# First stage of a fused attention and convolution block: value tiles one key step later, other order of loads, low parts and first key products

**Trace summary.** One profiled execution on the slowest core, in us unless ns is written; L12 is line 12 of the kernel. 1 busy time (PEld: TensorE's weight loads), 2 busy tenths in 40 slices (PEclk: granted clock), 3 DMA queues, 4 the chain that ended last, 5 costly groups with the idle time before them and its releaser, 6 DMA issues. The chain is left out here.

```text
span 482.8 us, 7901 instructions; the slowest of 8 cores (478.0 to 482.8 us)
## 1 busy us (share of the span) xinstructions
PE 456.4 (95%) x3148; PEld 418.2 (87%) x3148; DVE 333.6 (69%) x480; ACT 240.5 (50%) x424; POOL 131.1 (27%) x100
## 2 busy tenths in 40 slices
PE   6599999999999999999999999999999999998792
PEld 2598889889789889989988988998998999998792
DVE  1656667479879578597677858855758357999844
ACT  2634564337635425544454562552357238688532
POOL 0310421010520111151111133111102226998522
PEclk9999999999999999999999999999999999999897
DMA  7999971135194020348120039302009485875301
GB/s 196 327 333 342 287 255 44 45 130 175 48 305 172 1 87 1 126 152 291 45 87 2 1 130 302 135 1 88 1 3 327 174 301 198 254 240 190 126 1 43
DMA packets 20920, 72.04 MB, mean 149 GB/s; under 512 B 2706, under 2 KB 4114, under 8 KB 20756
## 3 DMA queue, kind: packets, MB, share of 16 engines
q1 hardware_dynamic: 20884, 71.54, 44.3%
HBM read 71.01 MB, written 0.52 MB: 148 GB/s over the span
## 5 line engine op out<-in xcount | busy, mean ns | idle before, releaser
L353 PE MATMUL keep_ps<-at_wv_hi,at_h_hi 128*128 128x256 f32 x320 | 92.0, 288 | 0.0
L353 PE MATMUL keep_ps<-at_wv_lo,at_h_hi 128*128 128x256 f32 x320 | 90.4, 282 | 0.0
L353 PE MATMUL keep_ps<-at_wv_hi,at_h_lo 128*128 128x256 f32 x320 | 90.4, 282 | 0.0
L863 DVE TENSOR_REDUCE at_peak<-keep_ps 79x1 f32<-79x1280 f32 x32 | 47.4, 1485 | 52.5 <-PE keep_ps L393 52.5
L662 ACT ACTIVATE at_prob<-keep_ps,at_peak 79x1280 f32<-79x1280 f32 x32 | 42.4, 1326 | 79.0 <-DVE at_peak L863 43.5
L353 PEld LDWEIGHTS keep_ps<-at_wv_hi,at_h_lo 128*128 128x128 f32 x320 | 61.6, 193 | 0.0
L353 PEld LDWEIGHTS keep_ps<-at_wv_hi,at_h_hi 128*128 128x128 f32 x320 | 60.9, 190 | 0.3
L353 PEld LDWEIGHTS keep_ps<-at_wv_lo,at_h_hi 128*128 128x128 f32 x320 | 60.7, 190 | 0.0
L795 POOL TENSOR_SCALAR at_prob<-at_prob,at_weight 79x1280 f32<-79x1280 f32 x16 | 21.3, 1334 | 142.3 <-DVE at_weight L872 142.0
L344 PE MATMUL keep_ps<-at_h_hi,at_wk_hi 128*128 128x512 f32 (+1 forms) x192 | 49.9, 369 | 6.9 <-issue 4.5
L344 PE MATMUL keep_ps<-at_h_lo,at_wk_hi 128*128 128x512 f32 (+1 forms) x192 | 48.7, 363 | 0.0
(11 more groups left out here) (199 smaller groups left out, 846.1 us busy)
## 6 DMA issues: line engine op xcount, KB each, us to landing
cf_unit<-in_w_f SPq DMA_DIRECT2D x40, 512.0 KB, 4.8
at_unit<-in_mod_t SPq DMA_DIRECT2D x32, 512.0 KB, 6.9
at_unit<-in_w_f SPq DMA_DIRECT2D x16, 512.0 KB, 4.2
sx_x<-in_x_t SPq DMA_DIRECT2D x8, 640.0 KB, 15.7
at_kv_raw<-in_w_k SPq DMA_DIRECT2D x8, 512.0 KB, 8.4
at_kv_raw<-in_w_v SPq DMA_DIRECT2D x8, 512.0 KB, 4.2
at_unit<-in_w_scale SPq DMA_DIRECT2D x6, 512.0 KB, 16.1
at_unit<-in_w_shift SPq DMA_DIRECT2D x4, 512.0 KB, 16.0
```

What stands on the lines that cost most here:

```text
L353: last = nc.tensor.matmul(out, h[:, kt, tok], w[:, kt // 4, cols], start=(kt == 0 and part == 0), stop=(kt == KT - 1 and part == 2))
L863: nc.vector.tensor_reduce(peak[0:QROWS, s:s + 1], score_banks(g, s), AX.X, ALU.max, negate=True).then_inc(peak_done, 1)
```

**Starting point.**

- time, median of 3 runs: 485.36 us (482.35 to 544.04)
- profiled execution: 484.88 us, span 482.8 us (core 5)
- TensorE busy: 456.4 us (95%)
- VectorE busy: 333.6 us (69%)
- ScalarE busy: 240.5 us (50%)
- GpSimd busy: 131.1 us (27%)
- DMA: 72.04 MB, mean 149 GB/s
- mean granted TensorE clock, dies 0 and 1: 0.989, 0.989

**Reference program.**

```python
# layer 0 (layer 1 is a Conformer convolution of the same width)
shift, scale, gate = split(silu(c) @ mod_w[0] + mod_b[0], 3)
h = x * (1 + scale) + shift                # 1024 tokens x 1024 channels
hc = ctx * (1 + cscale) + cshift           # 256 context tokens, from silu(c_ctx)
w_q, w_k, w_v, w_z = split(attn_w_in[0])
q, k = rope(h @ w_q), rope(h @ w_k)        # 8 heads, 2 maps of 64
kc, vc = hc @ w_k, hc @ w_v
a = softmax(q1 k1) - lam * softmax(q2 k2)  # keys: tokens and context
y = (rms_norm(a @ v) * silu(h @ w_z)) @ w_out
x = layer_norm(ALPHA * x + gate * y)
```

**Patch.** The load of the first half of the value weights goes behind the token tile of `kt` 1, that of the second half behind the token tile of `kt` 4 (before: ahead of the token tiles 1 and 3), and ScalarE splits them after tiles 1 and 4 (before: 0 and 2). VectorE makes the low part of tile 0 ahead of the row sums of tile 1, and that of tile 1 behind the row sums of tile 2 but ahead of its modulation (before: behind the modulation of the next tile, as all others still are). In the first key step the order is high by high, low weights by high tokens, high weights by low tokens, and each waits only for its own operand. The value step of `kt` follows the key step of `kt + 1`; the last two follow the last key step.

```diff
@@ SyncE
             load_unit(("first", kt, 0))
-            if kt in (1, 3):
-                load_kv(("v", 0, kt // 2))
             if kt >= XS:
                 sp.wait_ge(h_done, 2 * (kt - XS) + 2)
             sp.dma_start(x_in_place[:, kt, :], io["x_t"][kt]).then_inc(x_in[kt % XS], 16)
+            if kt in (1, 4):
+                load_kv(("v", 0, kt // 4))
@@ TensorE, key_step
-            for part, (wt, hs) in enumerate(((wk_hi, h_hi), (wk_hi, h_lo), (wk_lo, h_hi))):
+            for part, (wt, hs) in enumerate(((wk_hi, h_hi), (wk_hi, h_lo), (wk_lo, h_hi)) if h > 0 or kt > 0 else
+                                            ((wk_hi, h_hi), (wk_lo, h_hi), (wk_hi, h_lo))):
+                if h == 0 and kt == 0 and part > 0:
+                    pe.wait_ge(*((kv_lo, 1) if part == 1 else (h_lo_done, 1)))
@@ TensorE, first stage
-        for kt in range(KT):
-            pe.wait_ge(h_hi_done, kt + 1)
-            pe.wait_ge(h_lo_done, kt + 1)
-            if kt == 0:
-                pe.wait_ge(kv_lo, 1)
-            last = key_step(kt)
-            if kt == KT - 1:
-                last.then_inc(k_ready, 1)
-            if kt + 2 < KT:
-                pe.wait_ge(mod_ready, 2 * kt + 3)
-                scale(kt + 2)
+        def step_values(kt):
             if kt == 0:
                 pe.wait_ge(row_done, 2)
             if kt % 4 == 0:
                 pe.wait_ge(kv_lo, kt // 4 + 2)
             for tile in range(VHALF - 1):
                 value_step(kt, tile, ps[:, value_banks[tile], 0:PAIR])
+
+        for kt in range(KT):
+            pe.wait_ge(h_hi_done, kt + 1)
+            if kt > 0:
+                pe.wait_ge(h_lo_done, kt + 1)
+            last = key_step(kt)
+            if kt == KT - 1:
+                last.then_inc(k_ready, 1)
+            if kt + 2 < KT:
+                pe.wait_ge(mod_ready, 2 * kt + 3)
+                scale(kt + 2)
+            if kt > 0:
+                step_values(kt - 1)
+        step_values(KT - 1)
@@ ScalarE
-            if kt in (0, 2):
-                split_high(("v", 0, kt // 2))
+            if kt in (1, 4):
+                split_high(("v", 0, kt // 4))
@@ VectorE (LOW_FIRST is (2,))
         for kt in range(KT):
+            if kt == 1:
+                split_low(0)
             wait_unit(dve, ("first", kt, 0))
...
+            if kt in LOW_FIRST:
+                split_low(kt - 1)
             dve.wait_ge(scale_sums, kt + 1)
...
-            if kt > 0:
+            if kt > 1 and kt not in LOW_FIRST:
                 split_low(kt - 1)
         split_low(KT - 1)
```

More of the change, by code:

```diff
@@ L62 @@
 UNIT_RING, EARLY_RING = 5, 5
+LOW_FIRST = (2,)
 EARLY_MODS = (MOD_PER_SLOT, MOD_PER_SLOT + 1)
@@ L516, in on_tensor @@
         scale(1)
+        def step_values(kt):
+            if kt == 0:
+                pe.wait_ge(row_done, 2)
+            if kt % 4 == 0:
+                pe.wait_ge(kv_lo, kt // 4 + 2)
+            for tile in range(VHALF - 1):
+                value_step(kt, tile, ps[:, value_banks[tile], 0:PAIR])
         for kt in range(KT):
             pe.wait_ge(h_hi_done, kt + 1)
-            pe.wait_ge(h_lo_done, kt + 1)
-            if kt == 0:
-                pe.wait_ge(kv_lo, 1)
+            if kt > 0:
+                pe.wait_ge(h_lo_done, kt + 1)
             last = key_step(kt)
```

**Forecast.** TensorE was taken to bound the kernel (95% busy), but not in the first stage, where it waits for a low part. -2.8 - 1.4 + 1.5 = -2.7 us gave 482.7 us, from 479.5 to 486.2, in 8 of 10.

**Outcome.** Run time went up by 0.85%.

The changed kernel takes 488.48 us (median of 5 runs, 487.78 to 489.17). The ratio is 1.0085, with a 95% interval of 1.0068 to 1.0103: the kernel is slower, by 4.2 us in the medians and by 4.1 us by the ratio, which is an estimate of its own and need not be the quotient of two medians. The profiled execution took 487.88 us; its slowest core is core 4, with a span of 485.8 us where core 5 had 482.8 before. TensorE is busy for 458.8 us (456.4 before). DMA bytes are the same (72.04 MB).

A forecast was written before the change was run, and what follows sets the result against it.

The forecast's parts named there:

- lead at the third key step: First stage: third key step near 36.8 us instead of 39.6, so 2.8 us won and kept from there on.
- full rate earlier: Early products: less idle time may bring TensorE to full rate earlier, worth up to 3 us; half taken, -1.4 us.
- value step at the end: End of first stage: one value step moved behind the last key step, costing 1.5 us of TensorE.
- the wait that the change set out to remove: Before the first key step: TensorE idle 4.53 us for the low part of token tile 0, made at 21.65.
- The four terms given behind 27.9: From second to third key step: key step 3.4 us, scale 3.4, modulation 0.3, low part 1.5.
- The way named for the other side: TensorE's new gap between 26 and 28 us keeps half rate one period longer, 3.3 us more; end near 487.
- the loop of 5.6 us: From the third key step: scale, modulation, low part and key step repeat every 5.6 us, value tiles in the gap.

**Why the prediction was wrong.**

The main cause of the slowdown is the move of the value steps behind the next key step. With it undone and all else as changed, the kernel took 485.33 us, a ratio of 1.0031 (1.0012 to 1.0051) to the kernel before instead of 1.0085 (1.0068 to 1.0103). So it carries about 0.54% of the 0.85%, or 2.6 of 4.1 us; by the two intervals, anything from 1.3 to 3.9 us (an estimate). Made alone it gave 1.0032 (1.0013 to 1.0051).

It acts in two ways. One value step now stands behind the last key step: 1.2 us on the slowest core, 1.5 on the others (7.45 to 7.48 us from the last key step to the query product, against 6.0 in the mean before). And the second key step loses the value step that stood next to it. Before, one value step and the second key step stood back to back, from 29.8 to 35.7 us on the slowest core, and all eight cores had the full rate by 35.8. After, the second key step stands between an idle stretch and a scale product, whose matmuls are two columns wide, and the next such pair ends at 42 us. A core whose rate does not rise in the second key step waits for that pair. In one execution each of the three kernels with the value steps at their old places, 1 core of 24 was still at the low rate at 38 us; in one each of the five kernels with them moved, 16 of 40 were, the last of each until 40.7 to 42.8 us. The slowest core after started its first query product at 74.40 us, against 71.6 for a core of the same execution whose rate rose at 34; that is 2.8 us, nearly all of the 3.0 us by which the two profiled spans differ (485.8 and 482.8).

Whether the idle stretch itself or the missing neighbour keeps the rate low is not shown. For the idle stretch: with dummy products in it, four cores with at most 0.7 us of idleness left started the query product at 69.3 to 70.1 us, and four with 2.4 to 4.2 us at 74.3 to 75.3. Against it alone: the products were also a neighbour of large matmuls; with loads and splits of the value weights at their old places, five cores with 1.3 to 1.7 us idle stayed low until 40.5 to 42.4 us, and three with 2.2 to 2.9 us had the full rate by 34. How the 2.6 us divide between the two ways on average was not measured.

The sum that was forecast was -2.8 (lead at the third key step), -1.4 (full rate earlier) and +1.5 (value step at the end), -2.7 us. On the slowest cores of the profiled executions it was -0.3 at the third key step, +1.2 in the period behind it, at the low rate until 42 us, +0.9 in the next, and +1.2 for the value step: +3.0 us (71.37 to 74.40). Point by point:

- The first key step would start at 18.7 us instead of 23.2, its scale product end near 26. Right: 18.85 and 25.6.
- The low part of tile 1 would take 1.5 us, and the second key step start at 27.9. Wrong: 3.62 us and 29.98, because GpSimd's split of the value weights, moved behind tile 1, ran from 25.99 to 28.49 us and VectorE stood still beside it. With that split held back the low part took 1.49 us and the key step started at 26.9 to 28.7; but the kernel was still 0.53% slower than before. The Trainium skill, page "SBUF — State Buffer", section "Who interferes with whom", says that a VectorE operation with two inputs in SBUF and a GpSimd operation that reads SBUF hold a shared pair of ports in turn, each for its whole instruction; the trace agrees within 0.15 us (28.49, plus an operation of 1.49, is 29.98, and the low part ended at 29.84).
- Such a collision already stood in the trace of the kernel before, and was part of the wait that the change set out to remove. On core 5, and alike on five other cores (2.16 to 2.33 us), GpSimd's split held up the small operation that writes the modulation, which takes 0.22 us alone, just ahead of the low part of tile 0:

```profile
19.31 2.40 POOL L790 TENSOR_TENSOR at_wv_lo<-at_kv_raw,at_wv_hi 128x1024 fp32r<-128x1024 f32 x1 [2.02 <-ACT at_wv_hi L605]
19.58 2.16 DVE L965 TENSOR_SCALAR at_mod<-at_shift,keep_vec 128x2 f32<-128x2 f32 x1
```

- The third key step would start near 36.8 us. Wrong on the slowest core: 39.29. Besides the collision, the sum left out the first value step there, 2.7 us at the low rate and not in any gap. (The four terms given behind 27.9 add up to 8.6 us, which makes 36.5.)
- With less idle time TensorE would reach the full rate earlier, a credit of 1.4 us. This step failed, and of all steps it bears most on the outcome, as the kernel stayed slower with the collisions taken out. The idle time had not become less; it had moved, from 4.53 us before the first key step to 4.38 us before the second, and the rate of the slowest core rose at 42.0 us instead of 35.8. In place of the credit stood a loss, 1.2 us in the one period. The way named for the other side, that this gap keeps the rate low for longer and the end comes near 487, is near what happened, but it lay outside the range that was given. What the prediction weighed was one core; the time is the slowest of eight, each with its own moment of rise.
- From the third key step on the change would leave the loop of 5.6 us alone. Wrong twice: once by the rate, and once because the second split, now behind tile 4, held up VectorE for 1.10 us, and that period took 6.50 us. With loads and splits of the value weights at their old places the 6.5 us were gone, and the kernel took 487.66 us, a ratio of 1.0067 (1.0046 to 1.0088), not clear of the 1.0085 of the full change.
- The value step behind the last key step would cost 1.5 us. Right: 1.2 us on the slowest core, 1.5 on the others.
- Early products would run at half rate with the granted clock column full. Right for the core that was read, but not in general: the column reads 1.00 up to a core's first change of rate, and where the rate later fell it reads 0.50.

The predicted win was not free even without the losses. With only the early low parts and the new first key step, the kernel took 484.39 us, a ratio of 1.0006 (0.9984 to 1.0028): the split at its old place then met the row sum of the next tile (3.39 us instead of 1.22), and the second key step of a slow core started at 32.16 us, against 32.54 before.

**What to carry to other kernels.**

Work that fills a gap while a chain is being waited for may do more than use the time. Here, with one value step taken from beside a key step, 16 of 40 cores were still at half rate at 38 us, against 1 of 24. Moving the start of a chain earlier is worth only what its next link can take; follow the new chain to its next wait, with every engine that shares something with it at the new moment, and look in the trace of before for operations that already take ten times their usual length. Where the time is the slowest of several cores, look at all of them, and budget for the core whose rate rises last.

**What the runs showed of the hardware that was not expected.**

- Matmuls ran at two rates, 1280 columns in 1.07 or in 0.58 us. The granted clock column reads 1.00 for either until a core's rate has changed for the first time, and agrees with the durations from then on: with the dummy products, core 3 reads 1.00 up to 22 us, with parts of a key step 1.07 us apart (19.65 to 20.72), and 0.50 from 26 us on, where they are 1.07 us apart too (30.70 to 31.77).
- Low-rate stretches went on through unbroken work for very different times: 12.5 us on core 5 of the kernel before (23.2 to 35.7); and with the same hole of 1.93 us and the same work, the rate rose 4 us after it on one core and 12.5 us after it on another (near 33 us, and at 42.3).
- The rate fell on a core that was busy throughout (4.00 of 4.00 us, granted clock 0.85 in the mean and 0.50 behind it), after a scale product of sixteen two-column matmuls. Another core had the full rate (nine products in 2.33 us), idled for 4.24 us, and was at the low one for the next 11 us. What decides was not found here.
- A VectorE row sum with two inputs in SBUF was held up as well (3.39 us for 1.22) beside a GpSimd subtraction of 2.7 us, and so was an operation on 128x2 elements (2.16 us for 0.22).
